# Eight-core decoder layer: decay tables, two scan-side additions and the pooling weights moved in the instruction order of a fused kernel

### What does this kernel compute?

```
mod = silu(c) @ w_ada + b_ada            -> sh1, sc1, g1, sh2, sc2, g2
h   = layernorm(x) * (1 + sc1) + sh1
u_ssm, u_pool, g_a, g_b = split(h @ w_in)
y_a = glu(gelu(S5 scan of u_ssm))        # a complex diagonal recurrence along time
y_b = ((trailing mean of u_pool over 2, 4, 8, 16 tokens - u_pool) @ w_pool, 4 groups) * scale @ w_pool_out
x   = layernorm(ALPHA*x + g1 * ((sigmoid(g_a)*y_a + sigmoid(g_b)*y_b) @ w_out))
x   = layernorm(ALPHA*x + g2 * mlp(layernorm(x)*(1 + sc2) + sh2))
```

### Which lines change?

It moves calls within the programs of three engines; TensorE's program is not touched, and no instruction is added or left out.

- On ScalarE decay(5) to decay(8) each stand ahead of the projection evictions behind which they stood.
- On VectorE mod2_add(0) and mod2_add(1) stand behind scan(10) and scan(12), no longer behind scan(9) and scan(11). pool_tail(0), (1) and (2) stand behind scan(13), (14) and (15), no longer behind scan(12), (13) and (14).
- On GpSimd the load of w_pool stands behind that of the pooling input's second weight block and a wait for scan(11) (x_rdy of 4), no longer behind the wait for all scans and the first GLU load.

```diff
             table(3)
 
+            decay(5)
             evict_u("uo", 0, 1)
             tro(7)
             evict_u("uo", 0, 2)
             evict_ug(6)
-            decay(5)
-
+
+            decay(6)
             evict_u("uo", 0, 3)
             for i_ in range(4):
                 tsb(i_)
             evict_u("uo", 0, 4)
             evict_ug(7)
-            decay(6)
-
+
+            decay(7)
             evict_u("uo", 0, 5)
             for i_ in range(4, 8):
                 tsb(i_)
             evict_u("uo", 0, 6)
             evict_u("uo", 0, 7)
             evict_ug(8)
-            decay(7)
-
+
+            decay(8)
             evict_u("uo", 1, 0)
             evict_u("uo", 1, 1)
             evict_ug(9)
-            decay(8)
...
             for n in range(8, 16):
                 scan(n)
-                if n in (9, 11):
-                    mod2_add(n // 2 - 4)
-                if n in UQ_WITH:
-                    pool_tail(UQ_WITH[n])
+                if n in (10, 12):
+                    mod2_add(n // 2 - 5)
+                if n - 1 in UQ_WITH:
+                    pool_tail(UQ_WITH[n - 1])
...
             load(("wq", 1), w_in[3])
+            g.wait_ge(x_rdy, 4)
+            load(("wpool",), w_pool, cols=2048)
             g.wait_ge(x_rdy, 8)
             full(g, "y", 7, 1)
             load(("glu", 0), w_glu[0])
-            load(("wpool",), w_pool, cols=2048)
             load(("ga", 0), w_in[4])
```

### What did one profiled run look like?

How to read it: one execution, slowest core, us unless ns; L and a number is a source line. 1 busy time by engine, 2 the same in 40 slices (tenths; PEclk the granted TensorE clock), 3 DMA queues, 4 the chain that set the end, 5 groups by cost and what they waited for, 6 DMA issues and landing times.

```text
span 1974.0 us, 24898 instructions; the slowest of 8 cores (1951.8 to 1974.0 us)
## 1 busy us (share of the span) xinstructions
PE 1750.4 (89%) x9716; PEld 832.7 (42%) x9716; DVE 750.7 (38%) x1219; ACT 483.7 (25%) x671; POOL 61.3 (3%) x87
## 2 busy tenths in 40 slices
PE   0337769786999999999999999999999999999996
PEld 0333433442444444444444444444444444444443
DVE  6673765565622121212586003410143003310178
ACT  2353352332311111110265320023100330023111
POOL 0000000000000000000000000000000000000000
PEclk9958867687999999999999999999999999999998
DMA  9996202436357777796708578533444334443632
GB/s 190 207 168 151 86 1 43 69 60 101 81 86 135 130 128 134 128 166 129 226 1 150 97 127 147 100 64 65 85 86 82 60 72 86 86 73 63 117 131 86
DMA packets 47953, 207.15 MB, mean 105 GB/s; under 512 B 2144, under 2 KB 2400, under 8 KB 42976
## 3 DMA queue, kind: packets, MB, share of 16 engines
q0 software_dynamic: 41648, 164.21, 49.0%
q1 hardware_dynamic: 6192, 41.36, 5.9%
HBM read 361.37 MB, written 8.39 MB: 187 GB/s over the span
## 4 chain that ended last, share of the span: by engine, by line
PE 74%; DMA 11%; DVE 8%; issue 3%; ACT 3%; DVEq 0%; POOL 0%; ACTq 0%; POOLq 0%; SPq 0%
PE bank L491 49%; PE bank L797 19%; DMA s_arena<-w_ada 4%; DMA s_arena<-w_out 2%; PE bank L774 1%; PE bank L572 1%; DMA s_arena<-x_prev 1%; DMA s_arena<-w_in 1%; DMA s_arena<-w_pool 1%; DVE s_arena L1570 1%; DMA s_arena<-w_ff 1%; DMA s_arena<-x_own 1%; PE bank L498 1%; PE bank L520 1%; DVE s_arena L1283 1%
## 5 line engine op out<-in xcount | busy, mean ns | idle before, releaser
L491 PE MATMUL bank<-s_arena 128*128 128x512 bf16 x4384 | 976.2, 385 | 20.9 <-DMA s_arena<-w_pool 10.9
L491 PEld LDWEIGHTS bank<-s_arena 128*128 128x128 bf16 x4384 | 432.8, 99 | 550.9 <-issue 71.9
L797 PE MATMUL bank<-s_arena 128*128 128x512 bf16 x2048 | 442.8, 379 | 0.0
L797 PEld LDWEIGHTS bank<-s_arena 128*128 128x128 bf16 x2048 | 200.4, 98 | 241.6
L1106 ACT ACTIVATE s_cdb<-bank 128x512 f32<-128x512 f32 x128 | 76.3, 596 | 608.2 <-PE bank L491 608.1
L1543 DVE TENSOR_TENSOR s_arena<-bank,s_arena 128x512 f32<-128x512 f32 x96 | 66.4, 692 | 410.8 <-PE bank L797 410.8
L1026 ACT ACTIVATE s_arena<-bank 128x512 f32<-128x512 f32 x96 | 57.3, 597 | 346.5 <-PE bank L491 346.5
L774 PE MATMUL bank<-s_arena 128*128 128x512 bf16 x512 | 112.0, 379 | 2.9 <-DMA s_arena<-w_out 2.1
L498 PE MATMUL bank<-s_crep,s_arena 128*128 128x1 bf16 x1024 | 28.9, 164 | 73.0 <-DMA s_arena<-w_ada 73.0
L1108 ACT ACTIVATE s_arena<-s_cdb 128x512 bf16<-128x512 f32 x128 | 80.5, 629 | 12.1 <-ACT s_cdb L1106 0.4
L774 PEld LDWEIGHTS bank<-s_arena 128*128 128x128 bf16 x512 | 49.7, 98 | 62.3 <-issue 3.9
(11 more groups left out here) (201 smaller groups left out, 1105.1 us busy)
## 6 DMA issues: line engine op xcount, KB each, us to landing
s_arena<-w_ff POOLq DMA_DIRECT2D x32, 2048.0 KB, 15.1
s_arena<-w_ada POOLq DMA_DIRECT2D x24, 2048.0 KB, 21.3
s_arena<-w_in POOLq DMA_DIRECT2D x12, 2048.0 KB, 22.6
s_arena<-x_own SPq DMA_DIRECT2D x16, 1024.0 KB, 7.9
s_arena<-x_prev SPq DMA_DIRECT2D x8, 1024.0 KB, 12.4
s_arena<-w_glu POOLq DMA_DIRECT2D x4, 2048.0 KB, 17.6
s_arena<-w_out POOLq DMA_DIRECT2D x4, 2048.0 KB, 29.5
out<-s_arena SPq DMA_DIRECT2D x7, 1024.0 KB, 3.9
```

The source lines that it names most:

```text
L491: i = t.matmul(fb(b)[:, 0:cols], lhsT=lhs(kc), rhs=rhs(kc), start=(kc == 0), stop=(kc == n - 1))
L797: i = t.matmul(fb(b), lhsT=aT(f)[:, j * 128:(j + 1) * 128], rhs=w[:, f, :], start=(f == 0), stop=(f == 15))
```

### What were the times without the change?

| | us, where no other unit stands |
|---|---|
| median of 3 runs | 1981.89 (1981.34 to 1984.82) |
| the profiled execution | 1975.57 |
| its span, core 3, the slowest | 1974.0 |
| spans of the eight cores | 1951.8 to 1974.0 |
| TensorE busy with matmuls | 1750.4 (89% of the span) |
| VectorE, ScalarE, GpSimd busy | 750.7, 483.7, 61.3 |
| one block of GLU or projection weights, as it lands | 2048 KB |
| w_pool, as it lands | 512 KB |

### Faster or slower?

New time over old: 0.9896, so faster.

The changed kernel takes 1959.5 us in the median of 16 executions, the kernel before 1982.1 on the same chips: a ratio of 0.9896, with a 95% interval of 0.9877 to 0.9915. That is 20.6 us less by the ratio and 22.6 by the two medians, where 25.9 were predicted. Some executions here and in the experiments were 80 us or more longer, with a lower clock on one die; the ratios leave them out, and the medians count them.

What follows compares the result with a forecast made beforehand. TensorE, busy 89% of core 3's span, was taken as the bound, with gains only in its waits before 530 us. 2.8 + 6.6 + 10.9 + 5.6 = 25.9 us off the 1981.89 median gave 1956.0 us, range 1947 to 1968.

Steps and rivals of the forecast that it cites:

- The three waits: TensorE's waits ahead of u_own(0, 4), y(15) and pw(0) go: 2.8, 6.6 and 10.9 us.
- The margin of 1.6 us at block 15: scan(15) done by 447.1 us, TensorE ready for y(15) at 448.68, so its 6.6 us wait goes.
- (b): adac(1)'s weights land when they did, or decay(5) fails: 2.8 and 1.3 us lost, 1960.1 us; chance 0.07.
- (c): VectorE stays the bound at block 15, the margin is lost: 9.2 us back, 1965.2 us; chance 0.09.
- (d): GLU load replaces w_pool as the wait, at the first val: 10.9 and 1.7 us back, 1968.6 us; chance 0.03.
- What was costed at nothing: Moving decay(6) to decay(8) and both modulation additions gains 0 us, covered by TensorE's projections or adac(1)'s DMA.
- the 3.8 us ahead of y(10): y(10)'s wait for its scan goes, but the wait for adac(1)'s weights grows as much: 0 us gained.
- The clock: Slow work behind removed waits, u_own(0, 4), y(15), pool_in(3) and 40 matmuls, returns to full clock: 5.6 us.
- rival (a): Clock does not come back, other short waits keep it low: 20.3 us gained, 1961.6 us; chance 0.14.
- The 10.9 us for w_pool: Ahead of pw(0), TensorE's wait for the w_pool load goes once it is issued earlier: 10.9 us.
- The last stretch: From pw(3) to the end, as long as now; the prediction is wrong if it changes by over 5 us.
- Rival (e): Slower: granted clock falls to 0.81 in the dense stretch, 530 to 800 us alone costing 63 us, 2019 us; chance 0.04.

Runs made afterwards that it cites:

- e1: Kernel before with only the load of w_pool moved: 1961.06 us against 1972.51, ratio 0.9937.
- e2: Kernel before with only the three pooling tails moved one block later: 1966.54 us, ratio 0.9972.
- e3: Kernel before with only the four decay tables moved: 1969.30 us, ratio 0.9978.
- e4: Kernel before with only the two modulation additions moved: 1973.71 us, ratio 1.0007.
- e9: Changed kernel, unaltered, timed again on another chip against the kernel before: 1948.43 us against 1972.58, ratio 0.9880.
- e5: Changed kernel with decay(6) to decay(8) put back behind the evictions: 1960.60 us against the kernel before's 1985.28, ratio 0.9860.
- e6: Changed kernel with both modulation additions put back behind scan(9) and scan(11): 1961.92 us, ratio 0.9888 to the kernel before.
- e11: Changed kernel plus 16 unneeded 512-column matmuls directly ahead of y(15): 1951.17 us, ratio 0.9887 to the kernel before.
- e7: Changed kernel with adac(1)'s weights issued ahead of the pooling input's first block, same queue: 1950.28 us against the kernel before's 1985.28, ratio 0.9818.
- e10: Changed kernel with adac(1)'s weights issued first, repeated on another chip: 1937.16 us against the kernel before's 1972.58, ratio 0.9823.
- e8: Changed kernel plus 40 unneeded 512-column matmuls ahead of TensorE's wait for adac(1)'s weights: 1958.54 us, ratio 0.9878 to the kernel before.

### Why was the prediction right, and which step of it failed?

**The three waits: right.** All three went, for the reasons given, and e1 to e4 price them one by one: 12.4 us with the load of w_pool, 5.5 with the tails, 4.3 with the tables. Their terms were 10.9 + 1.7, 6.6 + 1.3 + 1.3 and 2.8 + 1.3. The margin of 1.6 us at block 15 held: scan(15) ends 3.1 us ahead of y(15) on core 1, and y(15) waits for it on no core of either profile. No GLU load came late: up to pw(3) the stretch is 34.0 us as before. So rivals (b), (c) and (d) did not come. In block 10, where no wait was to be left, y(10) still waits 0.6 us on one core of e9's profile.

**What was costed at nothing: right.** decay(6) to decay(8) (e5) and both additions (e4, e6) are worth nothing that shows, and the 3.8 us ahead of y(10) went into the wait for adac(1)'s weights. That wait was to be some 13 us; it is 10.9 to 14.6 over the cores in the first profile, 13.0 in the mean.

**The clock: half of it failed.** The step reads that "each pair of rows is the same work with and without the wait". For u_own(0, 4) (5.67 to 4.36) and the 40 matmuls (10.45 to 8.79) that held: 3.0 of 5.6 us came back. (The 4.38 beside the 5.67 in the earlier trace rows was itself a time at 0.81; where the clock was full, it is 5.30 to 3.61, 1.7 us.) For y(15) (4.4 to 4.45) and pool_in(3) (8.30 to 9.12 on core 1; 9.1 to 9.3 for its stretch in the mean) it did not: 2.6 us stayed. The rows that compared y(15) with y(14) were not the same work in the same place. y(14) stands behind a projection of 32 matmuls of 512 columns; y(15) stands behind y(14)'s 24 matmuls of 128 columns, a wait of 0.84 us and eight transposes. In the kernel before the clock was down already ahead of the long wait. The windows of the kernel before say so, core 3 (granted clock third from the end):

```profile
444.00:447.00 3.00, 2.83 (x23) 1.46 (x23) 2.90 (x6) 1.38 (x3) 0.00 (x0) 0.96 0.00 0
447.00:449.00 2.00, 1.01 (x8) 0.77 (x8) 1.72 (x5) 0.75 (x2) 0.00 (x0) 0.50 0.00 0
...
455.00:459.00 4.00, 3.69 (x21) 1.63 (x21) 3.48 (x4) 0.60 (x1) 0.00 (x0) 0.50 0.01 4
```

During y(14) it is 0.96, during the eight transposes 0.50, 1.2 GHz, and only then come the 6.63 us of wait. On six of the eight cores these transposes take 1.01 us, as on this one; on the other two 0.66 and 0.72, so there the clock fell while they ran. The changed kernel, core 1, has the same fall without the wait:

```profile
447.00:450.00 3.00, 2.78 (x23) 1.44 (x21) 2.50 (x6) 1.39 (x3) 0.00 (x0) 1.00 0.00 0
451.00:455.00 4.00, 4.00 (x27) 1.73 (x23) 3.48 (x4) 1.62 (x2) 0.00 (x0) 0.51 0.01 4
```

TensorE is busy for all of the second stretch, which is y(15), at half the clock. By the Trainium skill (TensorE: Matmul & The Clock Gate, Part 1) activity restores the clock. e11 agrees for y(15), 4.45 to 3.07 us with dense matmuls straight ahead; in the changed kernel taking the wait away did not restore it. With 2.6 us taken off, the sum is 23.3 us, against 22.6 by the medians and 20.6 by the ratio, and 24.1 and 23.7 in e9.

The time alone does not tell the forecast from rival (a), 20.3 us and 1961.6: the median of 1959.5 lies between the two, and the 20.6 us of the ratio lie at (a). It is the stages that tell: half of the slow clock came back, which neither of them said.

**One size was taken from one core.** The 10.9 us for w_pool are core 3's. Over the cores that stretch was 6.2 to 11.7 us and its mean shrank by 9.0. The slowest core decides the time, and the two slowest of that execution, cores 3 and 1, had 11.4 and 11.7 us there; how much of the 1.9 us counts is not shown. e1's 12.4 us hold 10.9 + 1.7 as well as 9.0 + 1.9.

**The last stretch.** It was to stay within 5 us. It grew by 4.5 in the mean of the first profile and by 2.0 in e9's, so it is inside. In the first, cores 0 and 1 carry most of it, with the 0.81 near the end (9.2 and 11.4 us over the mean of before). A rest of 1 to 2 us is left: six of the runs with w_pool's load moved, e1, e5, e6, e7, e9 and e10, have 1450.6 to 1451.8 us there in the mean, e11 has 1451.1, and the four without it, the kernel before and e2 to e4, have 1449.0 to 1450.0. e8 has the load moved too, and 1449.3. One wait goes with this: TensorE's wait for w_out, around 950 us, is 0.9 to 1.2 us in the mean of the cores in the four without it, 1.4 to 2.1 in those with it, and 0.8 in e8. That can make up to 1.2 us of the rest. Why this load comes later against TensorE, and whether w_pool's move brings it about, no run shows.

Rival (e), the slower case, did not come: from 530 to 800 us the clock is 1.00 as before. It is not absent either, since 0.81 was seen late on two cores of one execution; it cost these cores some 10 us, and the median of the 16 lies 11.7 us under that execution.

### What carries over to other kernels?

Idle time counts where it ends last: 16.8 us of waits for tables on VectorE and 3.8 us ahead of y(10) were worth nothing that could be measured, while a wait of 2.8 us was worth 4.3, for it stood on TensorE with nothing late behind it and dense work after it. When a wait goes, claim its slow clock only if what runs before the wait is dense too, as it was for the two waits here that gave it back; look at the last short matmuls ahead of it, which tell by their duration whether the clock was already down. And before ordering engines anew, look for two loads in one queue whose order is not that of their use: swapping two lines gave 11.3 us, more than the tails and tables together (9.8).

### What did the runs show of the hardware that was not expected?

- TensorE's clock falls from 2.4 to 1.2 GHz and back with short work and no long wait in between: a granted clock of 1.00 in y(14) and 0.51 in y(15), with 0.84 us of wait and eight transposes between them. In e8 it fell at the start of y(11) on core 7, with 11.6 us of dense matmuls, a wait of 2.84 us and adac(1) ahead of it, and inside y(11) on core 2, with no gap since the filler began 15 us earlier.
- The 32 matmuls of pool_in(1) took 7.07 us on three cores of the changed kernel's first profile, 8.0 to 8.2 on three and 8.9 to 9.1 on two, for the same work. So adac(1) to y(15), which holds three such products, took 48.7 to 52.5 us over the cores of that one execution.
- Cores 0 and 1 had a granted clock of 0.81 for 50 us of dense work close to the end, after 270 us of equally dense work at 1.00 from 530 us on, while two neighbours with the same program, as dense, had 1.00.
- Two blocks of 2 MB in one queue land in order, the second 27.9 us after its issue. Issued first, the same block landed in about 17.8 us (17.7 in e7, 17.9 in e10).
